# GpSimd's weight subtractions tied to ends of VectorE operations

### What does this kernel compute?

```python
def block(qi):                       # layer 2, for 8 heads and blocks of 128 queries
    p = jax.nn.softmax(jnp.einsum('bqhcd,bkhcd->bhcqk', qi, kf) * scale, axis=-1)
    w = p[:, :, 0] - lam * p[:, :, 1]
    return jnp.einsum('bhqk,bkhe->bqhe', w, vf)
...
h = rms_norm(x, p['norm2'][i]) * (1 + sc2) + sh2      # every layer
f = conv_ffn(h, rows, cols, p['ffn_w_up'][i], p['ffn_conv_w'][i], p['ffn_conv_b'][i], p['ffn_w_down'][i])
x = x + gt2 * f.astype(x.dtype)
```

### What was edited?

GpSimd's subtraction of certain jobs waits, besides for w_hi, for a semaphore of VectorE: in the attention for w_ready (the end of the joining operation L1771 of the next tile, for the tiles at which ScalarE rounds weights), at each feed-forward's norm for the end of the six sums of squares (first two jobs) and for the end of the last low part of h (jobs 3 and 4). Jobs 3 and 4 of the feed-forward are multiplied in another order: all products with w_hi first, then, after the wait for w_lo, those with w_lo.

```diff
@@ -496,9 +496,31 @@
 
         @block.gpsimd
         def _(pl):
+            low_after = {}
+            for layer in range(DEPTH):
+                n = first["up", layer]
+                for i in range(2):
+                    low_after[n + i] = sums_done, SUMS * (2 * layer + 1)
+                    low_after[n + 2 + i] = h_ready, KT * split_norms[2 * layer + 2]
+                if KINDS[layer] == 2:
+                    n0, n_out = first["diff_in", layer], first["diff_out", layer]
+                    for h in range(HEADS):
+                        for tile in range(5):
+                            rounded = []
+                            if h + 2 < HEADS and tile % 2 == 0:
+                                rounded += ROUNDED_AT[n0 + 3 * (h + 2) + tile // 2]
+                            if (h, tile) == (HEADS - 2, 0):
+                                rounded += ROUNDED_AT[n_out]
+                            o, _, k1 = DIFF_EARLY.get((h, tile - 1) if tile else (h - 1, 4), (0, 0, 0))
+                            if k1 == EARLY:
+                                rounded += ROUNDED_AT[n_out + o + 1]
+                            if 5 * h + tile + 2 <= 5 * HEADS:
+                                low_after |= {n: (w_ready, 5 * h + tile + 2) for n in rounded}
             for n, t in enumerate(TILE_OF_JOB):
 
                 pl.wait_ge(hi_done, n + 1)
+                if n in low_after:
+                    pl.wait_ge(*low_after[n])
                 at = COLUMNS[n]
                 nc.gpsimd.tensor_tensor(w_lo[t % RAW][:, at], w_raw[t % RAW][:, at], w_hi[n % SLOTS][:, at].bitcast(F32),
                                         ALU.subtract).then_inc(lo_done, 1)
@@ -510,6 +532,22 @@
                 for k, (a, b) in enumerate(terms):
                     mm = nc.tensor.matmul(out, a, b, start=(k == 0), stop=(k == len(terms) - 1), skip_group_check=skip)
                 return mm
+
+            def job_low_last(n, ps):
+
+
+                j, r = n % SLOTS, TILE_OF_JOB[n] % RAW
+                pe.wait_ge(hi_done, n + 1)
+                for w, parts in ((w_hi[j], (h_hi, h_lo)), (w_lo[r], (h_hi,))):
+                    if w is w_lo[r]:
+                        pe.wait_ge(lo_done, n + 1)
+                    for k in range(KT):
+                        for h in parts:
+                            for c0, c1 in HALVES:
+                                mm = nc.tensor.matmul(ps[:, c0:c1], w[:, k * P:(k + 1) * P], h[:, k, c0:c1],
+                                                      start=(k == 0 and w is w_hi[j] and h is h_hi),
+                                                      stop=(k == KT - 1 and w is w_lo[r]), skip_group_check=True)
+                mm.then_inc(job_done, 1)
 
             def job(n, ps, nk, hi, lo):
 
@@ -974,6 +1012,8 @@
                         mod_group(acc[slot], m)
                     if place == 1:
                         first_pair(n - 1, result[0:2], KT * split_norms[2 * layer + 1])
+                    elif what == "up" and place in (2, 3):
+                        job_low_last(n, result[slot])
                     elif what == "up" and place:
                         job(n, result[slot], KT, lambda k: h_hi[:, k, :], lambda k: h_lo[:, k, :])
                     elif what == "down":
```

### What did one profiled run look like?

One profiled execution on the slowest core, in us unless ns is written; L12 is line 12 of the kernel. 1 busy time (PEld: TensorE's weight loads), 2 busy tenths in 40 slices (PEclk: granted clock), 3 DMA queues, 4 the chain that ended last, 5 costly groups with the idle time before them and its releaser, 6 DMA issues.

```text
span 3193.8 us, 52252 instructions
## 1 busy us (share of the span) xinstructions
PE 2992.1 (94%) x22030; PEld 2877.5 (90%) x22030; DVE 2137.6 (67%) x3771; ACT 1001.9 (31%) x1538; POOL 860.4 (27%) x404
## 2 busy tenths in 40 slices
PE   5999999989999989999989888889999997999998
PEld 3799999889999989999988777779999996999997
DVE  5587377566777778657855666758837755884884
ACT  2333233223222233222332333433323333332332
POOL 0133333322222223323322111123333330333332
PEclk8999999999999999999999999989999998999999
DMA  8343433411111243333431111124333450222222
GB/s 350 137 157 121 150 120 129 143 48 60 50 52 58 78 142 118 121 135 111 158 102 61 38 37 44 53 100 155 120 123 115 139 184 14 76 73 80 93 86 80
DMA packets 99018, 336.42 MB, mean 105 GB/s; under 512 B 11616, under 2 KB 20064, under 8 KB 98016
## 3 DMA queue, kind: packets, MB, share of 16 engines
q1 hardware_dynamic: 87408, 316.07, 28.1%
q10 hardware_dynamic: 11376, 17.01, 1.5%
HBM read 325.24 MB, written 7.80 MB: 104 GB/s over the span
## 4 chain that ended last, share of the span: by engine, by line
PE 84%; DVE 11%; ACT 2%; issue 1%; DMA 1%; SPq 0%; ACTq 0%; DVEq 0%
PE acc L523 56%; PE acc L555 6%; PE acc L830 4%; PE acc L511 3%; PE acc L582 3%; PE acc L570 2%; PE acc L760 2%; PE acc L539 2%; PE acc L649 2%; DVE hgrn_qs L1623 1%; DVE ffn_sq L1400 1%; PE acc L690 1%; DVE ffn_rstd L1388 1%; DVE diff_prob L1771 1%; DVE h_lo L1424 1%
## 5 line engine op out<-in xcount | busy, mean ns | idle before, releaser
L503 POOL TENSOR_TENSOR w_lo<-w_raw,w_hi 128x1024 fp32r<-128x1024 f32 (+2 forms) x400 | 860.2, 2157 | 2303.7 <-ACT w_hi L1004 2303.3
L1871 DVE SCALAR_TENSOR_TENSOR ffn_acc_v<-acc,ffn_conv,ffn_acc_v 128x441 f32<-128x441 f32 (+3 forms) x880 | 542.9, 617 | 263.9 <-ACT ffn_acc_v L1337 263.9
L523 PE MATMUL acc<-h_hi,w_hi 128*128 128x320 f32 x2688 | 617.1, 311 | 0.0
L523 PE MATMUL acc<-h_hi,w_lo 128*128 128x320 f32 x2688 | 612.4, 309 | 0.0
L523 PE MATMUL acc<-h_lo,w_hi 128*128 128x320 f32 x2688 | 612.3, 309 | 0.0
L1871 DVE SCALAR_TENSOR_TENSOR ffn_acc_a<-acc,ffn_conv,ffn_acc_a 128x441 f32<-128x441 f32 (+3 forms) x880 | 543.3, 617 | 58.8 <-ACT ffn_acc_a L1337 50.1
L1004 ACT ACTIVATE w_hi<-w_raw 128x1024 fp32r<-128x1024 f32 (+2 forms) x400 | 371.4, 933 | 520.0 <-DMA w_raw<-in_wall 261.2
L523 PEld LDWEIGHTS acc<-h_hi,w_hi 128*128 128x128 f32 x2688 | 447.8, 188 | 5.0 <-issue 4.6
L523 PEld LDWEIGHTS acc<-h_lo,w_hi 128*128 128x128 f32 x2688 | 449.4, 188 | 0.0
L523 PEld LDWEIGHTS acc<-h_hi,w_lo 128*128 128x128 f32 x2688 | 449.4, 188 | 0.0
L1432 DVE SCALAR_TENSOR_TENSOR x<-acc,mod,x 128x512 f32<-128x512 f32 x320 | 160.7, 544 | 244.2 <-PE acc L523 217.7
(11 more groups left out here) (245 smaller groups left out, 4104.4 us busy)
## 6 DMA issues: line engine op xcount, KB each, us to landing
w_raw<-in_wall SPq DMA_DIRECT2D x552, 512.0 KB, 3.4
w_start<-in_wall SPq DMA_DIRECT2D x40, 512.0 KB, 10.5
x<-in_x SPq DMA_DIRECT2D x1, 2560.0 KB, 11.0
out_y<-pool_h SPq DMA_DIRECT2D x8, 320.0 KB, 2.3
pool_w<-in_pool_w ACTq DMA_DIRECT2D x2, 1024.0 KB, 7.1
pool_inv<-in_inv ACTq DMA_DIRECT2D x1, 1280.0 KB, 5.9
box_kept<-box ACTq DMA_DIRECT2D x1, 1088.0 KB, 14.4
box<-box_kept ACTq DMA_DIRECT2D x1, 1088.0 KB, 6.4
```

The source lines that it names most:

```text
L503: nc.gpsimd.tensor_tensor(w_lo[t % RAW][:, at], w_raw[t % RAW][:, at], w_hi[n % SLOTS][:, at].bitcast(F32), ALU.subtract).then_inc(lo_done, 1)
L523: mm = nc.tensor.matmul(ps[:, c0:c1], w[:, wk], h[:, c0:c1], start=(k == 0 and u == 0), stop=(k == nk - 1 and u == 2), skip_group_check=True)
L1871: ins = V.scalar_tensor_tensor(out=out, in0=src, scalar=conv[:, c10 + w:c10 + w + 1], in1=out, op0=ALU.mult, op1=ALU.add)
```

### How long did it take before?

| | before |
|---|---|
| median of 3 runs | 3197.68 us |
| profiled execution: its time, its span | 3195.63 us, 3193.8 us |
| mean granted TensorE clock | 0.974 |
| TensorE busy | 2992.1 us (94%) |
| VectorE busy | 2137.6 us (67%) |
| GpSimd busy, 400 subtractions (L503) | 860.2 us, 2.157 us each |
| chain of waits, by engine | PE 84%, DVE 11%, ACT 2% |
| L1771, 40 operations, shortest, median, longest | 0.350, 1.020, 3.124 us |
| L1769 (1 element a partition), most operations | 0.16 to 0.17 us |
| L1400 or L1424, one k-tile (512 and 128 columns) | 1.01 us in most k-tiles |

### What happened to the run time?

The kernel now needs 1.6% less time.

The changed kernel takes 3144.14 us, the median of 4 runs (3141.21 to 3146.48), against 3197.73 us for the kernel before (4 runs, 3195.78 to 3198.53). The ratio is 0.9835, with a 95% interval of 0.982 to 0.9849: 53.6 us less, or 1.65%.

What follows compares the result with a forecast made beforehand. TensorE was taken to bound the kernel, waiting for VectorE, which stands still behind GpSimd's subtractions. Attention 31 us plus norms 16 us made 47 us, so 3197.7 - 47 = 3151 us, range 3138 to 3170.

Steps and rivals of the forecast that it cites:

- The mechanism: VectorE beside GpSimd: an operation with two SBUF operands that meets a subtraction ends only when the subtraction does.
- The size at the attention: Attention: starting subtractions at the join's end brings back 28 to 35 us, counted as 31 in the sum.
- 35.6 us of stalls of VectorE: Attention: VectorE standing still, 27.9 us at 32 wide joins (L1771) and 7.7 us at the one-column L1769.
- 37.8 us of TensorE's waits at 18 places: Attention: TensorE's waits for the copy behind the join, taken as showing that VectorE's stalls do not vanish in slack.
- small collisions: Attention: with waits for ScalarE's exponentials, these remain, so less than all of 35.6 us comes back; no separate size.
- The size at the norms: Feed-forward norms: about 14 us from held k-tiles plus 2 or 3 us more, counted as 16 in the sum.
- layer 1 I assume like layer 2: Feed-forward norm of layer 1: assumed to match layer 2, where two subtractions hold up two k-tiles for 4.2 us.
- sums of squares and TensorE's clock: Norms: 2 or 3 us more for held-up sums of squares and for TensorE's clock after its idle time.
- The new order of the matmuls: Feed-forward, reordered jobs: 32 matmuls to do before w_lo is needed, which covers both subtractions.
- The other side: Attention: late w_lo costs TensorE 2.4 us at each of 26 jobs, nothing gained, about 3260 us; slower had chance 0.03.

### Why was the prediction right?

**The main cause.** Predicted were 3151 us, measured are 3144.14. The time fell because VectorE no longer stands still behind GpSimd's subtractions at places where TensorE waits for VectorE. The attention shows most of it: 32 wide joins of the softmax maps took 60.5 us before and take 32.6 us now, the one-column product in front of them went from 14.5 to 6.4 us, and TensorE's waits for the copy behind the join fell from 37.8 to 14.7 us. About half of what the attention gave is waiting of TensorE that is gone; the other half is TensorE's own work, which ran at a higher granted clock (0.97 instead of 0.93). With the attention's waits alone the kernel took 3164.23 us, where the kernel before took 3195.46 us beside it. When GpSimd was given a copy of 1.06 us at each of 15 of the old places, with the subtractions left late, the stalls came back and the kernel took 12.7 us longer than the same waits without the copies.

**The mechanism.** The prediction said that an operation of VectorE with two operands in SBUF that meets a subtraction ends only after it. The traces show just that: a join of 1.02 us that started 0.12 us after a subtraction of 2.37 us took 3.06 us, while reductions from PSUM beside a subtraction kept their length (0.95 us). The Trainium skill's page "SBUF — State Buffer", section "Who interferes with whom", gives the rule: VectorE and GpSimd share one pair of SBUF ports as an exclusive lock, which VectorE needs for two SBUF inputs (against a GpSimd instruction that reads SBUF) or in a 2-port mode, and whoever issues first blocks the other. This case agrees, with 3.06 us for the 1.02 us join, but for a small part: the join ended 0.81 us after the subtraction and not its whole length later.

**The size at the attention.** Predicted were 28 to 35 us, 31 in the sum; measured 31.2 us with that part alone and, with everything, 33.8 us between two landmarks, the wide reciprocals of the norms before and behind the attention. The prediction took 35.6 us of stalls of VectorE, saw them confirmed by 37.8 us of TensorE's waits at 18 places, and held a little back. The waits did not give that much: those for the copy behind the join fell by 23.1 us, and the wait for the projection's copy rose by 6.1, so 17.0 us came back as waiting. About as much came from a term that the prediction did not have in the attention, TensorE's clock. From reciprocal to reciprocal, first before and then after (us, then busy us of TensorE, its weight loads, VectorE, ScalarE and GpSimd, granted clock, DMA share, GB/s):

```profile
1659.30:2135.90 476.60, 406.08 (x2644) 366.82 (x2648) 304.22 (x537) 179.28 (x387) 78.08 (x39) 0.93 0.16 52
```

```profile
1648.80:2091.60 442.80, 390.70 (x2644) 355.17 (x2648) 276.67 (x537) 179.64 (x387) 74.85 (x39) 0.97 0.17 56
```

The same 2644 matmuls are recorded busy 15.4 us less, at a mean granted clock of 0.97 instead of 0.93; the other 18.4 of the 33.8 us are time in which TensorE stood idle. One place shows how: two products behind a wait of 3.30 us before, and behind one of 1.37 us after.

```profile
1820.03 1.93 PE L845 MATMUL acc<-diff_q,diff_turn 128*128 128x512 f32 x2 [3.30 <-DVE ffn_hf L1751]
```

```profile
1801.09 1.12 PE L883 MATMUL acc<-diff_q,diff_turn 128*128 128x512 f32 x2 [1.37 <-DVE ffn_hf L1791]
```

From 1820.3 to 1823.3 us the granted clock was 0.50, the lower of its two levels (1.2 GHz), and in the changed kernel from 1801.1 to 1804.1 us it was 1.00 (2.4 GHz). The copies of 1.06 us that were put back show the same halves: of the 12.6 us by which the attention grew, 6.3 us are busy time of TensorE (397.0 us against 390.7). So the stalls were rightly named as the cause, but that their sum came out as the gain is in part luck: less waiting than priced, and a clock that was not priced.

**The remainder.** The prediction held back some microseconds for small collisions, without saying where. They are at one operation, the scaling of two maxima (2 elements a partition, SBUF to SBUF): 6.8 us in 40 executions before, 17.5 us after. Where the next tile has 768 keys, two reductions of 0.95 us fill most of the subtraction's time. Where the next is the context tile with 128 keys, they take 0.28 us each, and the scaling meets the subtraction early. From the timeline of the changed kernel:

```profile
1827.82 2.37 POOL L525 TENSOR_TENSOR w_lo<-w_raw,w_hi 128x1024 fp32r<-128x1024 f32 x1 [17.66 <-DVE diff_prob L1811]
...
1827.99 0.28 DVE L1748 TENSOR_REDUCE small<-acc 128x1 f32<-128x128 f32 x1
1828.30 1.91 DVE L1749 TENSOR_SCALAR small<-small 128x2 f32<-128x2 f32 x1
...
1831.28 0.82 DVE L1742 COPY diff_k<-acc 128x640 f32<-128x640 f32 x1
```

The scaling takes 1.91 us where 0.17 us is its length alone, VectorE's copy of the projection comes later, and TensorE's wait for that copy is 12.2 us in 6 times, 6.1 us before. What another place for these subtractions would save was not tried.

**The size at the norms.** Predicted were 16 us, measured 17.1 us with that part alone, but the parts were not right one by one. I had 4.2 us for layers 0, 1 and 2 each, half of that for layer 3, and 2 to 3 us for sums of squares and TensorE's clock. Between landmarks the four feed-forwards gave 5.1, 2.8, 5.7 and 0.8 us and the sums at two mixers 1.9 and 1.1 us. The step that failed is "layer 1 I assume like layer 2": the stalls of VectorE there were alike (3.17 and 3.03 us at two k-tiles), but not the state of TensorE. Behind the two stalls TensorE waited 1.01 and 1.96 us in layer 0 and 0.55 and 1.97 us in layer 2, but in layer 1 only once, 1.98 us. The granted clock tells it (the column before the DMA share) in the 40 us from the norm's reciprocal of layers 0, 1 and 2, first before, then after:

```profile
122.80:162.80 40.00, 32.67 (x280) 31.37 (x273) 34.69 (x53) 12.86 (x23) 5.52 (x4) 0.91 0.42 151
1151.80:1191.80 40.00, 33.65 (x293) 32.14 (x286) 34.90 (x53) 14.10 (x24) 6.51 (x3) 0.91 0.43 151
2135.80:2175.80 40.00, 33.13 (x282) 31.82 (x273) 34.68 (x53) 13.36 (x23) 5.79 (x3) 0.87 0.42 150
```

```profile
122.10:162.10 40.00, 35.65 (x365) 34.48 (x358) 32.53 (x59) 17.71 (x28) 11.15 (x6) 0.96 0.45 159
1144.10:1184.10 40.00, 35.65 (x350) 34.68 (x343) 31.60 (x57) 16.79 (x27) 11.22 (x6) 0.91 0.43 152
2091.50:2131.50 40.00, 35.65 (x368) 34.48 (x358) 32.50 (x59) 17.69 (x27) 12.22 (x6) 0.96 0.45 159
```

In layers 0 and 2 TensorE had run short of work behind the stalled VectorE, and its clock then stood on the lower of its two levels (1.2 instead of 2.4 GHz) for a while: in layer 2, soon after the wait of 1.97 us, pairs of matmuls began 0.53 us apart instead of 0.29 us from 2158.3 to 2161.5 us. With the stalls gone, the mean granted clock rises from 0.91 to 0.96 in layer 0, and the feed-forward gains 5.1 us where VectorE's norm became 4.0 us shorter.

The rest lies in how slow the clock was at the beginning of the pair of up-projections. In its first 6 us the mean granted clock of layers 0 to 3 was 0.72, 0.55, 0.63 and 0.76 before, and 0.72, 0.54, 0.72 and 0.55 after. In layer 1, slow before and after, TensorE lagged behind VectorE when the first stall came, so that stall cost it no wait, and after the second its clock did not fall (1.00 in the 6 us from 1173.3 us): there was less to win. Layer 2 won at the beginning besides, an estimated 0.09 x 6 = 0.5 us by its two shares. In layer 3 VectorE's norm became 2.1 us shorter, but the feed-forward gave only 0.8 us, and the beginning of its pair had become slower: by the two shares an estimated 0.21 x 6 = 1.3 us, which is what is missing. Why these beginnings differ was not followed up.

**The new order of the matmuls.** The prediction said that the 32 matmuls in front of w_lo cover both subtractions. They do, but they were not needed: with the old order and all waits the kernel took 3145.15 us, a ratio of 0.9842 beside 0.9835. In layer 2 of the changed kernel GpSimd starts the two subtractions at 2112.23 us and needs 4.77 us for both. The first w_lo is thus there at about 2114.6 us, just before TensorE comes to that job at 2114.95 us, and the second five microseconds before its own job, which begins at 2122.07 us.

**The other side.** The way to a slower kernel was a TensorE that waits for w_lo that comes too late. It was priced with 26 jobs of 2.4 us; the change ties 24, and 9 of them are half as wide (1.27 us). No wait of that kind shows in the changed kernel's trace: the subtractions are later, but the weights are prepared some jobs ahead. When TensorE goes on after its wait for the projection's copy at 1832.24 us, for example, the low part of its job had been there since 1803.35 us.

### What carries over to other kernels?

A helper engine that is only 27% busy and hardly ever waited for (0.4 us in the kernel before) can still set the pace, by holding up another engine's operations at the moment they are on the path. Look for an operation whose longest execution is nearly its usual length plus the length of a helper's operation (3.12 us against 1.02 and 2.37 us here), and then for a wait of the busiest engine that occurs about as often. Price such a wait with what follows it, too: in this attention the busiest engine's own work behind the waits was slower by about as much as it got back in waiting (15.4 and 18.4 us). If the helper's result is not needed soon, start it at the end of the operation that it would hold up, ahead of a stretch of VectorE that reads PSUM and is at least as long; where that stretch is shorter (0.28 us reductions here), the stall only moves to the next operation.

### What did the runs show of the hardware that I had not expected?

An operation's size does not protect it. A scaling of two elements a partition from SBUF to SBUF was held up to 1.91 us, eleven times its 0.17 us, and in the kernel before a product of one element took 2.09 us beside a subtraction. The scaling has only one tensor input. The Trainium skill's page "SBUF — State Buffer", section "Who interferes with whom", says that a tensor_scalar can enter a 2-port mode, which uses the shared pair; that would explain it, but no run here shows the mode. A reduction from PSUM at the same place was not held (0.28 and 0.95 us).

A wide reciprocal from SBUF to SBUF was not held: in layer 2 of the changed kernel it began at 2091.56 us while two subtractions ran from 2087.78 to 2092.45 us, and it took its usual 4.15 us.

GpSimd's operation gets longer, too, where VectorE's began first. In the norm of layer 3 of the kernel before, VectorE's operation had begun at 2714.83 us, and the subtraction recorded from 2715.01 us took 2.79 us where 2.37 us is usual; at the norms of layers 0 to 2 the first of the two subtractions took 2.64 to 2.67 us in the same position.
